# Compression keys of the sample group kept row by row instead of position by position

**Profiler page.** One profiled execution on the slowest core, in us unless ns is written; L12 is line 12 of the kernel. 1 busy time (PEld: TensorE's weight loads), 2 busy tenths in 40 slices (PEclk: granted clock), 3 DMA queues, 4 the chain that ended last, 5 costly groups with the idle time before them and its releaser, 6 DMA issues. The chain is left out here.

```text
span 1708.5 us, 21775 instructions
## 1 busy us (share of the span) xinstructions
PE 1638.0 (96%) x8298; PEld 731.9 (43%) x8298; DVE 522.0 (31%) x1223; ACT 283.7 (17%) x649; POOL 58.9 (3%) x129
## 2 busy tenths in 40 slices
PE   8999999999988899899999999999999999999996
PEld 5456546666545575433333333333333333333332
DVE  4511342345235411421322222231322222231323
ACT  2302221244124500010110101010110101010111
POOL 5400100000000000100000000000000000000000
PEclk9999997899999999679999999999999999999999
DMA  9932535171434390669999999999999999999995
GB/s 349 366 137 74 180 107 98 50 254 54 147 97 130 87 238 0 250 251 403 419 417 418 418 417 418 417 419 418 417 419 416 419 417 418 418 416 420 416 419 220
DMA packets 138792, 506.16 MB, mean 296 GB/s; under 512 B 17926, under 2 KB 56186, under 8 KB 104888
## 3 DMA queue, kind: packets, MB, share of 16 engines
q1 hardware_dynamic: 134610, 481.73, 72.8%
q0 software_dynamic: 4080, 23.73, 3.6%
q10 hardware_dynamic: 54, 0.05, 0.0%
HBM read 498.32 MB, written 28.06 MB: 308 GB/s over the span
## 5 line engine op out<-in xcount | busy, mean ns | idle before, releaser
L2111 PE MATMUL bank<-wring,ex_xe 128*64 128x512 f32 x2048 | 455.5, 597 | 0.1
L2187 DVE TENSOR_TENSOR acc<-acc,bank 128x512 f32<-128x512 f32 (+1 forms) x198 | 121.0, 678 | 505.2 <-PE bank L2088 505.2
L2111 PEld LDWEIGHTS bank<-wring,ex_xe 128*64 128x64 f32 x2048 | 141.4, 137 | 308.8 <-issue 305.0
L2136 PE MATMUL bank<-wring,ex_atT 128*64 128x512 f32 x1024 | 226.8, 595 | 0.0
L2136 PEld LDWEIGHTS bank<-wring,ex_atT 128*64 128x64 f32 x1024 | 70.7, 137 | 133.3 <-issue 127.9
L2158 ACT ACTIVATE ex_oht<-bank 128x320 f32<-128x320 f32 x32 | 14.0, 438 | 574.9 <-PE bank L2120 574.9
L2073 PE MATMUL bank<-xn,ex_oh 128*64 128x512 f32 (+1 forms) x396 | 99.8, 622 | 2.8 <-DVE ex_oh L2176 2.8
L2088 PE MATMUL bank<-ex_ys,ex_oht 64*128 64x512 f32 x396 | 93.9, 606 | 0.8 <-ACT ex_ys L2145 0.8
L952 PE MATMUL bank<-uT,w_slots 128*128 128x320 f32 x256 | 81.0, 465 | 1.2 <-ACT zf L1085 1.2
L2210 DVE TENSOR_SCALAR ex_gt<-bank 128x512 f32<-128x512 f32 x32 | 22.1, 692 | 163.0 <-PE bank L2111 163.0
L1715 PE MATMUL bank<-zf,w_branch 128*128 128x320 f32 x256 | 69.1, 433 | 0.9 <-PEq L1277 0.9
(11 more groups left out here) (490 smaller groups left out, 1520.3 us busy)
## 6 DMA issues: line engine op xcount, KB each, us to landing
wring<-w_gu SPq DMA_DIRECT2D x128, 2048.0 KB, 18.3
wring<-w_dn SPq DMA_DIRECT2D x64, 2048.0 KB, 17.1
w_slots<-w_in SPq DMA_DIRECT2D x11, 2048.0 KB, 8.9
kv_linear<-cache_kv POOLq DMA_DIRECT2D x64, 256.0 KB, 5.4
kv_stage<-kv_linear SPq DMA_DIRECT2D x16, 1024.0 KB, 9.2
w_slots<-w_in SPq DMA_DIRECT2D x4, 1024.0 KB, 8.0
new_C_s<-state_ce POOLq DMA_DIRECT2D x4, 1024.0 KB, 5.1
sa_winkv<-cache_win_kv SPq DMA_DIRECT2D x8, 512.0 KB, 6.2
```

What stands on the lines that cost most here:

```text
L2111: last = pe.matmul(half(2 + gu, h), xe[:, k % 4, k // 4, :], m.wring[:, k // 2, o:o + H], start=False, stop=(k == KD - 1))
L2136: last = pe.matmul(half(4, h), atT[:, k % 4, k // 4, :], m.wring[:, 4 + k // 4, o:o + H], start=(k == 0), stop=(k == 7))
L2187: dve.tensor_tensor(part, part, m.bank[SCATTER_BANKS[r]][0:n, :], ALU.add).then_inc(s_acc, 1)
```

**Old kernel.**

| what | us |
|---|---|
| median of 3 runs (lowest to highest) | 1710.78 (1704.94 to 1713.12) |
| the profiled execution, its own time | 1710.34 |
| its span in the profile | 1708.5 |
| TensorE busy in the span | 1638.0 (96%) |
| VectorE busy | 522.0 (31%) |
| ScalarE busy | 283.7 (17%) |
| multiplications of the compression (L1362), busy | 56.2 |

**Computes.**

```python
N_KV, N_HD, CMP_STRIDE, CMP_LEN = 2, 64, 16, 32

def cmp_segments(rows, w):
    B, L = rows.shape[:2]
    R = CMP_LEN // CMP_STRIDE                                  # 2
    nseg = L // CMP_STRIDE                                     # 64
    seg = rows[:, :nseg * CMP_STRIDE].reshape(B, nseg, CMP_STRIDE, N_KV, N_HD)
    return jnp.einsum('bnsgd,rsde->rbnge', seg, w.reshape(R, CMP_STRIDE, N_HD, N_HD))
...
past = cache_kv[page_table, :, layer, c].reshape(B, past_len, N_KV, N_HD)     # c = 0 keys, c = 1 values
```

**Patch.** The tile kc[i] gets the layout [128, r, segment] in place of [128, sequence, position]. The copies still read each PSUM bank from first to last column and now write position r of segment n at column r * 256 + n, so that consecutive elements of a copy land 256 float32 (1024 bytes) apart. The multiplications read 256 consecutive columns, where they read every 16th column before. The number and size of transposes, copies and multiplications stay the same.

```diff
-        kc = [sb(f"sa_kc{i}", [128, 4, PAST]) for i in range(2)]
-        flat = [t[:, :, :].rearrange("p b n -> p (b n)") for t in kc]
+        kc = [sb(f"sa_kc{i}", [128, CST, 4 * NBLK]) for i in range(2)]
+        flat = [t[:, :, :].rearrange("p r n -> p (r n)") for t in kc]
...
                 for r in range(CST):
                     for g in range(2):
-                        rows = kc[i][g * HD:(g + 1) * HD, :, :].rearrange("p b (n r) -> p b n r", r=CST)[:, :, :, r]
-                        last = pe.matmul(m.bank[4 + 2 * i + g][:, h * 256:(h + 1) * 256], m.wc[g * HD:(g + 1) * HD, i, r, :], rows,
+                        last = pe.matmul(m.bank[4 + 2 * i + g][:, h * 256:(h + 1) * 256], m.wc[g * HD:(g + 1) * HD, i, r, :],
+                                         kc[i][g * HD:(g + 1) * HD, r, :],
                                          start=(r == 0), stop=(r == CST - 1))
...
                 for n in range(0, 8, 2):
-                    take(kc[i][:, n // 2, n % 2 * 512:n % 2 * 512 + 512], 128, 512, "cmp", i, h, n)
+                    k = index["cmp", i, h, n]
+                    act.wait_ge(s_tr, k + 1)
+                    act.activation(kc[i][:, :, n * 32:(n + 1) * 32].rearrange("p r n -> p n r"),
+                                   m.bank[k % 4][:, :].rearrange("p (n r) -> p n r", r=CST), ACT.Copy).then_inc(s_ea, 1)
...
                 for n in range(1, 8, 2):
-                    take(kc[i][:, n // 2, n % 2 * 512:n % 2 * 512 + 512], 128, 512, "cmp", i, h, n)
+                    k = index["cmp", i, h, n]
+                    dve.wait_ge(s_tr, k + 1)
+                    dve.tensor_copy(kc[i][:, :, n * 32:(n + 1) * 32].rearrange("p r n -> p n r"),
+                                    m.bank[k % 4][:, :].rearrange("p (n r) -> p n r", r=CST)).then_inc(s_ed, 1)
```

**After the run.** Faster: a run takes 1.3% less time than it did.

| what | before | after |
|---|---|---|
| median, us (lowest to highest of 4 runs each) | 1707.86 (1703.18 to 1713.12) | 1684.91 (1683.36 to 1686.36) |
| span of the profiled execution, us | 1708.5 | 1682.7 |
| first transposes of the stretch to the multiplication behind the last block, us | 75.87 | 50.77 |

The ratio of the times is 0.9865, with a 95% interval of 0.983 to 0.9899: the change makes the kernel about 23 us faster (17 to 29 us by the interval).

A forecast was written before the change was run, and what follows sets the result against it. TensorE was taken to bound the stretch: four shorter blocks save 26 us, copies and staging reload give back 5, leaving about 21 us and 1689 us, 8 times in 10 between 1680 and 1700.

The forecast's parts named there:

- The cause: Four compression blocks, bound by TensorE: a column read at every 16th place costs about twice a neighbouring one.
- The step that carried the sum: Compression multiplications: a record falls from 220 to about 118 ns, a block from 14.05 to 7.6 us, saving 26 us.
- The weight loads: Compression records: rival that loads, not stride, hold 220 ns; with copies four times as long, 1730 us; slower 0.05.
- The copies: PSUM copies writing 1024 bytes apart: up to twice as long; first transpose round loses 2 us, next two 1 us each.
- The staging reload: Second round of transposes, about 5 us sooner, may wait a microsecond for the last staging reload.
- The sum: Whole stretch: 26 us saved in four blocks, 5 us given back to copies and reload, about 21 us remaining.

**Why the prediction was right.**

- **The cause.** The time fell because TensorE reads neighbouring columns. In the four compression blocks, where TensorE is the bound, one block of 64 records went from 14.05 to 7.18 us, 27.5 us over four blocks. With the reads alone changed, layout and copies as before, the blocks took the same 7.18 us and the kernel 0.9866 of its time (0.9818 to 0.9914), against 0.9865 with the whole change. With the writes alone changed the blocks stayed at 14.05 us and the ratio was 1.0013 (0.9983 to 1.0043). This is shown.
- **The step that carried the sum** compared two groups of records in the profile before: as many weight rows and columns, but 220 ns for 256 strided columns in the compression against 237 ns for 512 neighbouring columns in the experts. Half of 237 gave 118 ns a record; 7.18 us / 64 = 112 ns came out. The saving was put at 26 us and is 27.5.
- **The weight loads** were the forecast's main doubt: if they had held the records at 220 ns, nothing would have been gained. They didn't: with the reads alone changed the same loads were made, and the blocks halved. The sign in the profile before was that the loader was busy 26.1 us and idle for about as long, 27.3 us of it put down to issue, during 56.2 us of multiplications. Now it is busy 24.4 us in 28.7 us; whether the loads would be the next limit is not tested.
- **The copies** were allowed twice their time, and 2 us of delay in the first round of transposes and 1 us in each of the next two. With writes 1024 bytes apart they took 1036 ns on VectorE (690 before) and 1060 ns on ScalarE (598 before), 1.5 and 1.8 times. Most of the 0.35 and 0.46 us a copy is hidden, because a transpose waits only for the copy four banks back, and the last copies of a round run under the next block. On the path the first block starts 0.7 us later than in a run with undisturbed copies (8.71 us from the first transpose with the change, 422.98 - 414.97 = 8.01 us in a run in which the copies step through PSUM and write runs of 32 neighbouring columns). The next two gaps between blocks grow by about 0.35 us each: the first of them was 446.72 - 442.59 = 4.13 us in the kernel before and 440.07 - 435.58 = 4.49 us with the writes alone changed. So it is 1.4 us in all, where the forecast had 4: this term was sized too large.
- **The staging reload** showed as forecast: the second round of transposes comes sooner and waits 1.25 us for the data of sequences 4 to 7; a microsecond was expected. The gap in which it lies grew from 4.13 us to 445.52 - 439.61 = 5.91 us, by about 1.4 us more than the copies explain. With the reads alone changed the wait is there too (0.97 us), so it follows from the shorter block.
- **The sum.** 27.5 us less about 2.4 us given back is 25.1 us in the stretch; the forecast had 26 less 5, that is 21. The 2.4 us are 1.4 for the copies and about 1.4 for the reload, less 0.45 us (8.46 - 8.01) that the kernel before lost to its lower clock ahead of the first block. The medians differ by 1707.86 - 1684.91 = 22.95 us. The forecast of 1689 us lies 4 us above the measured 1684.91, of which about 3 us is a smaller baseline: it was taken from a median of 1710.78. That the medians come within about a microsecond of the forecast saving, while the stretch saved 4 us more, is partly luck: the interval on the saving runs from 17 to 29 us.
- **Outside the stretch** the two traces differ by amounts that cancel: the stretch begins 3.64 us later after the change, and from its end to the end of the program 1682.7 - 474.49 = 1208.21 us pass, against 1212.55 before. The granted clock accounts for most of the second: over the first 26.77 us of the experts it was 0.95 after and 0.77 before, and 115 multiplication records stand there in place of 98, while the routing ahead of them ran at 0.50, the lower of the two levels (1.2 of 2.4 GHz), in both. What the first comes from is open: up to the stretch the clock was 0.96 after and 0.95 before. Single traces so can't settle differences of a few microseconds; the stretch, at a clock of 1.00 nearly throughout, can.
- **The rule on reads.** In a run with the old layout and another step in each of the four blocks, those that read every column, every 2nd, every 4th and every 8th took 7.18, 7.52, 14.75 and 15.01 us, beside 14.05 us for every 16th. The Trainium skill, "Advanced Engine Details and Errata", section "SBUF Cachelines", states that SBUF has 16-byte lines and that at least two accesses to one line are needed for full speed. The blocks agree: at a step of two columns a line holds two of the float32 that are read, and the block takes 7.52 us; at a step of four it holds one, and the block takes 14.75 us.

**What to carry to other kernels.**

Compare the busy time per moving column of a matmul group with that of another group of the same weight shape in the same profile: here a factor of two, with no idle time in front, pointed at the read pattern of the moving operand (float32, 64 partitions), and a run that changed the reads alone settled it. Let the PSUM copy, which has to be made anyway, put the data into the order that the multiplications read; and prefer to take the step on the PSUM side of that copy, since here reading PSUM at every 16th column left it at 690 and 597 ns, and writing SBUF 1024 bytes apart made it 1036 and 1060 ns. A halved block also asks for its data sooner: look at the loads that used to hide under it.

**What was unexpected of the hardware.**

The cost of TensorE's stepped read has about two levels from 4 to 64 bytes and doesn't grow steadily with the distance: 7.18 us a block at 4 bytes and 7.52 at 8, then 14.75, 15.01 and 14.05 us at 16, 32 and 64 bytes, the widest being the cheapest of the three; why, no run shows. The copies that step through PSUM by 64 bytes cost nothing extra on either engine (690 and 597 ns, as for neighbouring columns), while the same rearrangement on the write side costs 0.35 us on VectorE and 0.46 us on ScalarE for 512 columns.
